# Gate values in two halves, diagonals two slots ahead across the turns of a PEER mixer

**Trace summary.** One profiled execution on the slowest core, in us unless ns is written; L12 is line 12 of the kernel. 1 busy time (PEld: TensorE's weight loads), 2 busy tenths in 40 slices (PEclk: granted clock), 3 DMA queues, 4 the chain that ended last, 5 costly groups with the idle time before them and its releaser, 6 DMA issues.

```text
span 3710.4 us, 58003 instructions
## 1 busy us (share of the span) xinstructions
PE 3241.3 (87%) x17619; PEld 1712.6 (46%) x17619; DVE 2429.9 (65%) x5758; ACT 807.3 (22%) x1954; POOL 2110.3 (57%) x2172
## 2 busy tenths in 40 slices
PE   4996898599988998899889988998898899989877
PEld 3663565444544454445444544454445444533422
DVE  5463523757766776677667766776667767777695
ACT  2331001122222222222222222222222222222121
POOL 0012700466666666666666666666566666676575
PEclk9997999799999999999999999999999999999999
DMA  4344212899999999999999999999999999999997
GB/s 158 96 124 120 89 32 66 290 351 371 408 404 361 377 409 408 374 376 408 409 370 368 408 409 361 376 408 408 367 371 407 408 389 390 408 408 409 391 380 296
DMA packets 395689, 1239.76 MB, mean 334 GB/s; under 512 B 50834, under 2 KB 98326, under 8 KB 395216
## 3 DMA queue, kind: packets, MB, share of 16 engines
q0 software_dynamic: 302112, 1099.09, 76.6%
q1 hardware_dynamic: 91504, 134.41, 10.3%
q10 hardware_dynamic: 1728, 2.16, 0.2%
HBM read 1212.00 MB, written 31.94 MB: 335 GB/s over the span
## 4 chain that ended last, share of the span: by engine, by line
PE 53%; DMA 18%; DVE 10%; issue 7%; ACT 2%; POOL 2%; DVEq 0%; SPq 0%; ACTq 0%; POOLq 0%
PE ep_ps L1271 32%; DMA rings<-in_peer_v_dram,idx 15%; PE front_ps L1141 8%; PE ep_ps L1319 5%; PE front_ps L1193 3%; PE front_ps L1211 3%; DVE rings L1666 3%; DMA rings<-in_peer_u_dram,idx 2%; POOL rings L584 2%; ACT L1420 1%; ACT diag L1393 0%; DVE rings L1780 0%; PE front_ps L1202 0%; PE front_ps L1287 0%; PE front_ps L1220 0%
## 5 line engine op out<-in xcount | busy, mean ns | idle before, releaser
L1271 PE MATMUL ep_ps<-rings,diag 128*128 128x512 f32 x4096 | 2034.4, 625 | 288.4 <-ACT diag L1393 156.7
L584 POOL DMA_INDIRECT rings<-in_peer_u_dram,idx x1024 | 980.6, 958 | 777.2 <-issue 248.3
L1666 DVE CUSTOM_DVE_ANT_0 rings<-rings,x_ps 128x1024 f32<-128x1024 f32 x1024 | 1238.3, 1212 | 137.9 <-DMA rings<-in_peer_u_dram,idx 105.1
L584 POOL DMA_INDIRECT rings<-in_peer_v_dram,idx x1024 | 993.0, 970 | 470.6 <-issue 264.7
L1271 PEld LDWEIGHTS ep_ps<-rings,diag 128*128 128x128 f32 x4096 | 731.6, 195 | 1075.1 <-issue 772.5
L1393 ACT ACTIVATE diag<-ident,act_v 128x128 f32<-128x128 f32 x1024 | 347.7, 391 | 237.4 <-PE ep_ps L1271 141.6
L1211 PEld LDWEIGHTS front_ps<-h1T,wq_ring 128*128 128x128 f32 x2304 | 290.4, 199 | 63.5 <-issue 63.5
L1211 PE MATMUL front_ps<-h1T,wq_ring 128*128 128x128 f32 (+1 forms) x2304 | 290.7, 279 | 1.2 <-issue 1.2
L348 PE MATMUL job_ps<-rings,w_ring 128*128 128x352 f32 (+2 forms) x672 | 208.6, 473 | 7.7 <-ACTq L390 3.9
L1319 PE MATMUL ep_ps<-rings 128*128 128x352 f32 x576 | 197.1, 482 | 16.8 <-DVEq L1790 15.4
L1380 ACT ACTIVATE q_T<-front_ps 128x128 f32<-128x128 f32 (+1 forms) x144 | 38.5, 267 | 780.3 <-PE front_ps L1211 780.3
(11 more groups left out here) (349 smaller groups left out, 2877.5 us busy)
## 6 DMA issues: line engine op xcount, KB each, us to landing
wq_ring<-scratch_wq_tiles SPq DMA_DIRECT2D x144, 512.0 KB, 7.5
rings<-in_peer_u_dram,idx POOLq DMA_INDIRECT x1024, 13.7
rings<-in_peer_v_dram,idx POOLq DMA_INDIRECT x1024, 13.1
ops<-scratch_op_blocks SPq DMA_DIRECT2D x35, 256.0 KB, 8.7
scratch_wq_tiles<-in_w_q_dram SPq DMA_DIRECT2D x16, 512.0 KB, 5.1
w_ring<-in_w_in_dram SPq DMA_DIRECT2D x12, 512.0 KB, 3.9
rings<-in_w_in_dram SPq DMA_DIRECT2D x12, 512.0 KB, 3.9
xrow<-in_x_prompt_dram SPq DMA_DIRECT2D x8, 512.0 KB, 3.3
```

What stands on the lines that cost most here:

```text
L584: return pool.indirect_dma_start(out=ring, out_offset=None, in_=table, in_offset=bass.IndirectOffsetOnAxis(ap=index, axis=0))
L1271: mm = pe.matmul(out_ps[:, half, :], diag[:, s % RING, :], v[:, s % RING, half * 512:(half + 1) * 512], start=head == 0 and s == 0, stop=h ...
L1666: dve.tensor_tensor_reduce(u[:, s % RING, :], u[:, s % RING, :], x, 1.0, 0.0, ALU.mult, ALU.add, hu[:, par, s:s + 1]).then_inc(dots, 1)
```

**Old kernel.**

| what | value |
|---|---|
| time of the profiled execution | 3712.13 us |
| its span | 3710.4 us |
| granted TensorE clock, mean | 0.954 of full |
| TensorE busy | 3241.3 us (87%) |
| VectorE busy | 2429.9 us (65%) |
| GpSimd busy | 2110.3 us (57%) |
| ScalarE busy | 807.3 us (22%) |
| the weighted-sum matmuls (L1271), mean of one | 625 ns, 4096 of them |
| one gather of u, of v: issue to landing, median | 13.7 us, 13.1 us |
| ScalarE table loads at L1420 (gelu) and L1385 (exp) | 64 and 63, 1283 ns each |

**Task.**

```python
gate = jax.nn.softmax(best, axis=-1)              # best: the 16 best scores of a head
hu   = jnp.einsum('tkd,td->tk', peer_u[ic], xc)   # a dot of 1024 per token and expert
act  = jax.nn.gelu(hu, approximate=False) * gc    # gc: the gate
out  = jnp.einsum('tk,tkd->td', act, peer_v[ic])  # weighted sum of 1024-wide rows
```

**Change tried.** Gelu and gate are done in two halves of eight: the first gelu in ScalarE's slot 8, the first gate in VectorE's slot 10, the second halves at the end of the turn. The diagonals of the next turn's slots 0 and 1 are made in slots 14 and 15 from the first half. The exponential for the next turn moves from slot 4 to slot 7. The reciprocal of the softmax total moves from the end of the turn to slot 10. `act_ready` and `gelu_ready` now count halves.

```diff
+        HALF = TOPK // 2
+        GELU_AT, GATE_AT = HALF, HALF + 2
...
+            def gelu(turn, par, half):
+
+                cols = slice(half * HALF, (half + 1) * HALF)
+                act.wait_ge(dots, turn * TOPK + (half + 1) * HALF)
+                act.activation(act_v[:, par, cols], hu[:, par, cols], ACT.Gelu).then_inc(gelu_ready, 1)
+
...
                 def diagonal(s):
                     act.wait_ge(v_used, (turn - 1) * TOPK + s + 1)
-                    act.activation(diag[:, s % RING, :], t.ident[:, :], ACT.Copy, scale=act_v[:, 1 - par, s:s + 1]).then_inc(diag_ready, 1)
+                    gate = act_v[:, 1 - par, s:s + 1] if s < TOPK else act_v[:, par, s - TOPK:s - TOPK + 1]
+                    act.activation(diag[:, s % RING, :], t.ident[:, :], ACT.Copy, scale=gate).then_inc(diag_ready, 1)
 
                 for s in range(TOPK):
-                    if sums:
-                        if s == 0:
-                            act.wait_ge(act_ready, turn)
-                            for early in range(DIAG_LEAD):
-                                diagonal(early)
-                        if s + DIAG_LEAD < TOPK:
-                            diagonal(s + DIAG_LEAD)
+                    i = s + DIAG_LEAD
+                    if i == HALF and sums:
+                        act.wait_ge(act_ready, turn * 2)
+                    if i == TOPK and dots_left:
+                        act.wait_ge(act_ready, turn * 2 + 1)
+                    if i < TOPK and sums or i >= TOPK and dots_left:
+                        diagonal(i)
+                    if s == GELU_AT and dots_left:
+                        gelu(turn, par, 0)
...
-                    if s == 4 and dots_left and not last:
+                    if s == HALF - 1 and dots_left and not last:
                         exp_of(turn + 1, 1 - par)
...
                 if dots_left:
-                    act.wait_ge(dots, (turn + 1) * TOPK)
-                    act.activation(act_v[:, par, :], hu[:, par, :], ACT.Gelu).then_inc(gelu_ready, 1)
+                    gelu(turn, par, 1)
...
+                    if s == GATE_AT:
+                        gates(turn, par, 0)
                     if spread:
                         pick_slot(turn, par, (n + 2) % H, s)
-                step, steps = counted(turn_chain, turn * TURN_STEPS + (PICK_STEPS if spread else 0))
                 if spread:
                     dve.wait_ge(turn_chain, turn * TURN_STEPS + PICK_STEPS)
                     dve.sem_inc(waited_dve, 1)
                     dve.sem_inc(picked, 1)
-                dve.wait_ge(exp_ready, turn + 1)
-                step(dve.reciprocal(total[:, par, :], total[:, par, :]))
-                dve.wait_ge(gelu_ready, turn + 1)
-                dve.scalar_tensor_tensor(out=act_v[:, par, :], in0=act_v[:, par, :], scalar=total[:, par, :], in1=ex[:, par, :],
-                                         op0=ALU.mult, op1=ALU.mult).then_inc(act_ready, 1)
+                gates(turn, par, 1)
...
+            def gates(turn, par, half):
+
+                cols = slice(half * HALF, (half + 1) * HALF)
+                if half == 0:
+                    dve.wait_ge(exp_ready, turn + 1)
+                    dve.sem_inc(waited_dve, 1)
+                    dve.reciprocal(total[:, par, :], total[:, par, :]).then_inc(total_ready, 1)
+                    dve.wait_ge(total_ready, turn + 1)
+                    dve.sem_inc(waited_dve, 1)
+                dve.wait_ge(gelu_ready, turn * 2 + half + 1)
+                dve.sem_inc(waited_dve, 1)
+                dve.scalar_tensor_tensor(out=act_v[:, par, cols], in0=act_v[:, par, cols], scalar=total[:, par, :], in1=ex[:, par, cols],
+                                         op0=ALU.mult, op1=ALU.mult).then_inc(act_ready, 1)
```

More of the change, by code:

```diff
@@ L719, in steady_phase @@
             sem("picked"), sem("dots"), sem("gelu_ready"), sem("act_ready"), sem("diag_ready"), sem("v_used"))
-        exp_ready, sum_read, var_ready, std_ready, y_ready, y_stored, y_free = (
-            sem("exp_ready"), sem("sum_read"), sem("ep_var"), sem("ep_std"), sem("ep_y"), sem("ep_y_stored"), sem("y_free"))
+        exp_ready, total_ready, sum_read, var_ready, std_ready, y_ready, y_stored, y_free = (
+            sem("exp_ready"), sem("total_ready"), sem("sum_read"), sem("ep_var"), sem("ep_std"), sem("ep_y"), sem("ep_y_stored"), sem("y_free"))
         waited_pool, waited_dve, waited_pe, waited_sp = (sem(f"waited_{e}") for e in ("pool", "dve", "pe", "sp"))
@@ L1418, in a_turn @@
                 if dots_left:
-                    act.wait_ge(dots, (turn + 1) * TOPK)
-                    act.activation(act_v[:, par, :], hu[:, par, :], ACT.Gelu).then_inc(gelu_ready, 1)
+                    gelu(turn, par, 1)
                 else:
-                    act.wait_ge(act_ready, turn + 1)
+                    act.wait_ge(act_ready, turn * 2 + 1)
                     for e in range(EACH):
@@ L1467, in _ @@
             done = signals(dve)
-            TURN_STEPS = 17
+            TURN_STEPS = 16
             BLOCK_STEPS = 8
@@ L1684, in a_turn @@
                     dve.sem_inc(picked, 1)
-                dve.wait_ge(exp_ready, turn + 1)
-                step(dve.reciprocal(total[:, par, :], total[:, par, :]))
-                dve.wait_ge(gelu_ready, turn + 1)
-                dve.scalar_tensor_tensor(out=act_v[:, par, :], in0=act_v[:, par, :], scalar=total[:, par, :], in1=ex[:, par, :],
-                                         op0=ALU.mult, op1=ALU.mult).then_inc(act_ready, 1)
+                gates(turn, par, 1)
                 if spread:
-                    assert steps[0] == 1, steps
-                elif picks:
+                    return
+                if picks:
                     if sums:
@@ L1695, in a_turn @@
                         dve.sem_inc(waited_dve, 1)
+                    step, steps = counted(turn_chain, turn * TURN_STEPS)
                     pick(turn + 2, par, (n + 2) % H, step)
@@ L1698, in a_turn @@
                 else:
-                    dve.sem_inc(turn_chain, TURN_STEPS - steps[0])
+                    dve.sem_inc(turn_chain, TURN_STEPS)
+            def gates(turn, par, half):
[10 more added lines that the diff above has]
+                                         op0=ALU.mult, op1=ALU.mult).then_inc(act_ready, 1)
             def take_rows(b):
```

**Effect.** The edit saved 1.1% of the run time.

| what | before | after |
|---|---|---|
| median, us | 3706.35 | 3664.17 (3662.23 to 3669.68) |
| profiled execution, its span | 3712.13, 3710.4 | 3669.68, 3667.9 |
| granted clock, mean | 0.954 | 0.965 |

The ratio is 0.9887, with a 95% interval of 0.9869 to 0.9904: 42 us, or 1.1%, faster. The forecast was 3650, in a range of 3595 to 3702.

A forecast was written before the change was run, and what follows sets the result against it. The DMA engines were taken as the limit in query turns and as bounding the gain in four others; 8 us per block over seven blocks made 56 us, giving about 3650 us, range 3595 to 3702.

The forecast's parts named there:

- TensorE's ordinary bubble: At an ordinary turn boundary TensorE stood 2.68 us for the chain last dot, gelu, gate, diagonal; the change takes it off.
- At the jump two diagonals made beforehand cover 4 to 5 us of 11.4: At the loop's jump back TensorE stood 11.4 us; two diagonals cover two slots, some 4 to 5 us, not the rest.
- ScalarE's 9.00 us: At the loop's jump back ScalarE issued nothing for 9.00 us, given as why TensorE stood 11.4 us.
- The turns at the DMA ceiling gain nothing: In turns with the query work, transfers are at their ceiling, share 1.03 at 409 GB/s, so no gain was counted.
- 8 us per block, in four turns: In four turns taken to hold chunk products, bubbles sum to 16 us per block; 8 us was taken as gain.
- Seven blocks: Over the whole kernel, 8 us per block in seven blocks make 56 us.
- The table loads stay two per turn: On ScalarE, the first gelu follows the exponential directly and the second finds its table, so loads stay two per turn.
- The way to a slower kernel: VectorE's slot 10 waits for a late gelu; 64 turns at 0.6 us net give about 3745 us; chance of slower 0.10.

**Why the prediction held, and where its reasons did not.**

The main cause of the measured 42 us is a shorter stand of ScalarE when the program jumps back to the start of its loop over blocks. Before the change it issued nothing for 8.7 to 9.8 us at each of the five jumps, and TensorE stood 11.1 to 12.2 us for its first diagonal. After it ScalarE stood 5.2 to 6.9 us and TensorE 5.8 to 7.4, and the turn behind the jump gives 4.5 of the 7.6 us gained per block. Eight instructions without effect put ahead of the loop on ScalarE, in the otherwise unchanged old kernel, cut the two old stands to 4 us and 6.4 us and took the kernel from 3705.1 to 3681.7 us. So 23 of the 42 us need nothing of what the change is about. Its added instructions move ScalarE's loop code too; that this is what shortened the stand in the changed kernel is argued, not shown. The remaining 17 to 18 us are the change's own work: with gelu and gates in halves but no diagonal across the turn the kernel took 3673.6 us, 8 below the shifted old kernel, and the diagonals made ahead brought it to 3664.2, another 9. That split assumes that halves alone got the full 23 us from the place of the code; its turn after the jump took 43.64 us, against 42.48 in the shifted old kernel and 47.61 in the old one. How much of the 8 us is the table load that the second gelu is spared, no run separates.

Point by point:

- *TensorE's ordinary bubble (2.68 us for the last dot, gelu, gate and diagonal) disappears.* Right: TensorE's waits for ScalarE's diagonals fell from 156.7 us to 11.4 in all. Its mean sum matmul went from 625 to 620 ns and the granted clock from 0.954 to 0.965. With gelu and gate in halves but no diagonal across the turn, 106.2 us of these waits were left and 32 us were already gained, so these waits were mostly not worth their length.
- *At the jump two diagonals made beforehand cover 4 to 5 us of 11.4.* This is the step that failed. The size came out (11.4 to between 5.8 and 7.4 us), by luck: in the measured kernels there was no long stand of ScalarE left to cover. Without any diagonal made beforehand TensorE stood 6.6 to 6.8 us there, and with four slots made beforehand instead of two it stood 5.4 to 6.3 us and the time was the same (3664.5 us). I had read ScalarE's 9.00 us as the fixed cost of a jump; 5.67 us of VectorE at the same jump already said that about 3 of it was something else. Whether two diagonals would cover a stand of 9 us, no run tested.
- *The turns at the DMA ceiling gain nothing.* Right in the sum: the turns of heads 5, 6, 7 and 0, at 408 to 409 GB/s, together went from 182.6 to 183.2 us per block. Single ones moved: head 7 became 1.7 us shorter and head 5 2.4 us longer, and TensorE's waits for gathered v rows grew in the turns of heads 5 and 6, from 4.8 to 10.6 us per block. With the query weights cut to an eighth in their loads the change was worth 62 us by the medians (53 by the profiled executions) instead of 42, these four turns became 1.3 us shorter per block, and that of head 5 2.2 us shorter.
- *8 us per block, in four turns.* In the turns meant the measured value is 8.2, all of it in three of them (heads 1, 2 and 3). The fourth (head 4, 47.17 to 47.26 us) did not move in any run. I had taken it for a turn with chunk products and a bubble: it has neither. It holds the norm work, TensorE's sums waited there for no diagonal before the change either, and TensorE waits for the layer norm of the next block's rows (3.9 us in such a turn before, 4.5 after). That 8 came out with one turn too many is luck.
- *Seven blocks.* Mis-sized: the gain lies in the five blocks behind the five jumps (38.1 us) and the first ten turns (9.3), 47.4 us instead of 56. The last fourteen turns, outside the loop, have no jump, and with what follows them lost 1.7 us; the stretch before the first dot was 3.3 us longer, which leaves 42.5.
- *The table loads stay two per turn.* Nearly: gelu's went from 64 to 78, as a square root falls between the two halves in about two turns per block. At 1283 ns each that is 18 us of an engine that is busy 23% of the time. The Trainium skill, "ScalarE: Activation LUTs", section "What `ACT_TABLE_LOAD` costs", gives about 1283 ns for one, and the trace agrees. It adds about 1380 ns of drain for each change of table set, which does not show here: in the kernel before, at the jump, gelu started 1.30 us after its load had begun, and ScalarE's idle time before the 64 loads is 1.2 us in all.
- *The way to a slower kernel: VectorE stands 1 us or more in each turn at its slot-10 gate, for a gelu that is late.* It never did. At that gate it waited 17.0 us in all 64 turns together, for its own reciprocal. Its waits for gelu grew from 69.3 to 84.1 us, all of it at the gate at the end of the turn.

On the jump: the Trainium skill, "Runtime: NRT & Kernel Launch", section "Instruction fetch mechanics", says that a taken branch to code outside the two pages at hand has to fetch its page before it goes on. The traces agree in that VectorE stands 5.5 to 6.8 us at each jump and ScalarE never less than 3.9. That the longer stand of ScalarE is a second fetch in sequence is argued, not shown: moving the code removes it, but the attempt to bring it back in the new kernel by a shift of 247 instructions failed. The packets of the instruction queues speak for it. In the kernel before, with full and with light weights, ScalarE's first diagonal starts 1.39 to 1.52 us after an 8 KB packet has landed, at all ten jumps; at the first jump with full weights both come 0.7 to 1.0 us later than at the others. In the shifted old kernel that packet starts only 3.0 us after the first diagonal. The trace does not say which engine the packet is for.

**What to carry to other kernels.**

Where a kernel has a hardware loop, look at what each engine does at the jump, engine by engine, before giving a change credit for a gain there: a control that only shifts the code by a few instructions costs nothing to write, and here it was worth more (23 us) than the change's own work (17 to 18). TensorE lost 145 us of waits for diagonals here, but its waits for gathered rows grew by 54 (129.8 to 184.2 us), and the kernel gained 42: read the transfer rate in each stretch, and not only the length of a bubble. And look at each turn before counting it: one of the four turns in the sum had no bubble.

**What the runs showed of the hardware that I had not expected.**

At each of the five jumps back VectorE stood 5.5 to 6.8 us in all eight kernels. ScalarE stood 3.9 to 6.9 us, but 8.4 to 9.8 us in the two kernels with the old place of its code (with full and with light weights). TensorE stood 5.4 to 7.4 us, and 10.8 to 12.2 us in those two, where it waited for ScalarE. Eight semaphore increments ahead of the loop took 23 us off 3705. After each such stand TensorE's first four sum matmuls take 3.5 to 3.8 us instead of 1.98, nearly twice as long. The granted clock was 0.53 in such a stretch of the kernel before (2279 to 2283 us, after 11.4 us without work) and 0.50 in one of the kernel after (2248 to 2251.7 us, after 7.4 us), so about its lower level, 1.2 GHz.
